# Masking the first layer's scores on VectorE in place of TensorE, with the gated output product moved back in VectorE's step

**Profiler page.** How to read it: one execution, slowest core, us unless ns; L and a number is a source line. 1 busy time by engine, 2 the same in 40 slices (tenths; PEclk the granted TensorE clock), 3 DMA queues, 4 the chain that set the end, 5 groups by cost and what they waited for, 6 DMA issues and landing times. The chain is left out here.

```text
span 861.0 us, 12770 instructions; the slowest of 8 cores (710.6 to 861.0 us)
## 1 busy us (share of the span) xinstructions
PE 781.0 (91%) x4132; PEld 632.7 (73%) x4132; DVE 490.6 (57%) x1121; ACT 454.3 (53%) x1299; POOL 256.5 (30%) x530
## 2 busy tenths in 40 slices
PE   3799999999999999999999999995699997797875
PEld 2568888888888888888888888874588886764652
DVE  3578657656766666675765675663334332456513
ACT  4577655656656656666565655663333232347422
POOL 0254344344334343444434433432000000220000
PEclk9899999999999999999999999997699998898798
DMA  7762111111111112111111111110822313646400
GB/s 196 224 160 64 46 35 47 38 37 42 44 40 46 35 35 47 36 49 30 48 38 44 34 52 33 47 23 10 223 83 88 113 48 85 203 125 174 144 10 31
DMA packets 55355, 62.54 MB, mean 73 GB/s; under 512 B 7088, under 2 KB 39728, under 8 KB 55280
## 3 DMA queue, kind: packets, MB, share of 16 engines
q1 hardware_dynamic: 55280, 61.65, 25.9%
HBM read 55.57 MB, written 6.06 MB: 72 GB/s over the span
## 5 line engine op out<-in xcount | busy, mean ns | idle before, releaser
L111 PE MATMUL core_a_pj<-core_wide_h,core_a_xTh 128*128 128x512 f32 x512 | 215.8, 422 | 14.5 <-DVE core_wide_l L544 12.6
L112 PE MATMUL core_a_pj<-core_wide_l,core_a_xTh 128*128 128x512 f32 x512 | 204.3, 399 | 0.0
L113 PE MATMUL core_a_pj<-core_wide_h,core_a_xTl 128*128 128x512 f32 x512 | 204.3, 399 | 0.0
L479 ACT ACTIVATE core_a_p<-core_a_sc,core_a_nmax 128x256 f32<-128x256 f32 (+7 forms) x128 | 94.1, 738 | 55.1 <-DVE core_a_nmax L585 54.5
L111 PEld LDWEIGHTS core_a_pj<-core_wide_h,core_a_xTh 128*128 128x128 f32 x512 | 97.8, 191 | 32.8 <-issue 12.5
L113 PEld LDWEIGHTS core_a_pj<-core_wide_h,core_a_xTl 128*128 128x128 f32 x512 | 97.5, 190 | 24.1
L112 PEld LDWEIGHTS core_a_pj<-core_wide_l,core_a_xTh 128*128 128x128 f32 x512 | 98.0, 191 | 17.9
L465 ACT ACTIVATE core_a_aT<-core_a_tr 128x512 f32<-128x512 f32 (+2 forms) x96 | 47.1, 491 | 119.4 <-PE core_a_tr L371 119.2
L585 DVE TENSOR_REDUCE core_a_nmax<-core_a_sc 128x1 f32<-128x256 f32 (+7 forms) x128 | 93.5, 752 | 8.9 <-PE core_a_sc L355 7.6
L686 POOL TENSOR_TENSOR core_a_roped<-core_a_xcos,core_a_xsin 128x128 f32<-128x128 f32 x128 | 82.7, 665 | 44.5 <-DVE core_a_xsin L632 44.5
L386 PE MATMUL core_a_o<-core_a_v,core_a_aT 128*128 128x128 f32 x576 | 76.5, 279 | 0.6 <-ACT core_a_aT L465 0.6
(11 more groups left out here) (192 smaller groups left out, 1444.5 us busy)
## 6 DMA issues: line engine op xcount, KB each, us to landing
core_a_raw<-in_w_in_a SPq DMA_DIRECT2D x64, 256.0 KB, 2.9
core_p_raw<-in_w_b SPq DMA_DIRECT2D x24, 192.0 KB, 3.3
core_a_xraw<-in_xT SPq DMA_DIRECT2D x8, 512.0 KB, 7.4
core_oin<-in_x SPq DMA_DIRECT2D x8, 512.0 KB, 8.3
scratch_o<-core_a_og SPq DMA_DIRECT2D x64, 64.0 KB, 1.5
core_oin<-scratch_o SPq DMA_DIRECT2D x8, 512.0 KB, 5.9
core_oa_x<-in_x SPq DMA_DIRECT2D x8, 512.0 KB, 4.5
core_w_out_b<-in_w_out_b SPq DMA_DIRECT2D x2, 2048.0 KB, 19.5
```

The lines of the kernel that those rows point to most:

```text
L111: pe.matmul(out, stat[0], mov[0], start=first, stop=False)
L112: pe.matmul(out, stat[0], mov[1], start=False, stop=False)
L113: return pe.matmul(out, stat[1], mov[0], start=False, stop=last)
L479: act.activation(dst.rearrange("p (b n) -> p b n", b=len(ch)), sc[:, ch[0][0]:ch[0][0] + len(ch), 0:ch[0][2]], ACT.Exp, bias=nmax[:, mp:mp ...
```

**Starting point.**

| What | Value |
|---|---|
| Median of 3 runs | 859.58 us |
| Profiled execution, its own time | 862.67 us |
| Span of its slowest core (core 6) | 861.0 us |
| Spans of cores 4, 5, 6, 7 | 857.9, 855.5, 861.0, 857.5 us |
| Spans of cores 0, 1, 2, 3 | 710.6, 720.7, 846.8, 816.6 us |
| TensorE busy, core 6 | 781.0 us (91%) |
| VectorE busy, core 6 | 490.6 us (57%) |
| ScalarE busy, core 6 | 454.3 us (53%) |
| VectorE row maximum (L585), x128 | 93.5 us, 752 ns each |
| VectorE gated output (L604), x64 | 22.5 us, 351 ns each; idle before it 83.2 us, released by GpSimd (L700) |
| TensorE transposes of the attention (L371): longest wait for the low halves (L613) | 5.1 us, once |

**Computes.**

```python
def _masked_softmax(s, q_pos, k_pos):
    mask = (k_pos[None, :] // CHUNK) <= (q_pos[:, None] // CHUNK)
    return jax.nn.softmax(jnp.where(mask, s, -jnp.inf), axis=-1)

def _diff_core(q, k, v, lam, q_pos, k_pos):
    ...
    s = jnp.einsum('bqhd,bkhd->bhqk', q, k, preferred_element_type=jnp.float32) * (A_HEAD_DIM ** -0.5)
    p = _masked_softmax(s, q_pos, k_pos).reshape(b, A_HEADS, 2, sq, -1)
    a = p[:, :, 0] - lam * p[:, :, 1]
    return jnp.einsum('bhqk,bkhe->bqhe', a.astype(v.dtype), v)
```

**Change tried.** The mask product goes from the scores of the prompt tiles. After the scores are done, VectorE writes -1e30 into the 64x64 corner in PSUM (or, on the shared tile, adds a 128x128 table that is loaded once), waits for its own write, and then takes the maximum. The sample tile keeps its mask products. In VectorE's step the gated output product moves from before the low halves to behind them and behind the gate.

```diff
@@ scores (TensorE)
-                    elif k0 + n == (t + 1) * P:
-                        whole = t == role.shared
-                        block_mask(pe, consts, sc, bank, n, whole, consts["mask_q"][:, P:2 * P] if whole else consts["mask_q"][:, 0:P])
                     last = pe.matmul(out, ql[:, mp, :], km[:, mp, k0:k0 + n], start=False, stop=True)
@@ maximum (VectorE)
                 wait(dve, s_done, 2 * m + mp + 1)
+                if t != SAMPLE:
+                    bank, _, n = ch[-1]
+                    if t == role.shared:
+                        corner = sc[:, bank, n - P:n]
+                        dve.tensor_tensor(corner, corner, block_add[:], ALU.add).then_inc(masked, 1)
+                    else:
+                        dve.memset(sc[0:64, bank, n - 64:n], -1e30).then_inc(masked, 1)
+                    dve.wait_ge(masked, 2 * masked_before(m) + mp + 1)
                 dve.tensor_reduce(nmax[:, mp:mp + 1], sc[:, ch[0][0]:ch[0][0] + len(ch), 0:ch[0][2]], AX.XY, ALU.max,
                                   negate=True).then_inc(max_done, 1)
@@ step (VectorE)
-                if tail:
-                    m = c - 3
-                    wait(dve, coef_ready, m + 1)
-                    wait(dve, o_stored[m % 2], 16 * (m // 2))
-                    dve.scalar_tensor_tensor(out=og[:, m % 2, :], in0=o_ps, scalar=coef[:, m % 2:m % 2 + 1],
-                                             in1=gate[:, m % 3, :], op0=ALU.mult, op1=ALU.mult).then_inc(og_ready, 1)
                 if mid:
                     m, t = c - 1, tile_of(c - 1)
                     wait(dve, qk_hi, m + 1)
...
                     dve.scalar_tensor_tensor(out=gated[:], in0=gtanh[:], scalar=1.0, in1=pj[:, m % 2, 384:512],
                                              op0=ALU.add, op1=ALU.mult).then_inc(proj_free, 1)
+                if tail:
+                    m = c - 3
+                    wait(dve, coef_ready, m + 1)
+                    wait(dve, o_stored[m % 2], 16 * (m // 2))
+                    dve.scalar_tensor_tensor(out=og[:, m % 2, :], in0=o_ps, scalar=coef[:, m % 2:m % 2 + 1],
+                                             in1=gate[:, m % 3, :], op0=ALU.mult, op1=ALU.mult).then_inc(og_ready, 1)
@@ start (the table is loaded behind the other masks)
-            dve.wait_ge(masks_loaded, 32)
+            dve.wait_ge(masks_loaded, 48 if role.shared else 32)
```

More of the change, by code:

```diff
@@ L164, in layer_a_heads @@
         masks = sb("a_masks", [P, 2 * P + MASK_K])
+        block_add = sb("a_block_add", [P, P]) if role.shared else None
         lam4, lamp = aT[:, 0:2, :], aT[:, 2, :]
@@ L190, in layer_a_heads @@
         qk_turned, qk_hi, qk_lo, q_doubled = (sem(f"a_{n}") for n in ("qk_turned", "qk_hi", "qk_lo", "q_doubled"))
-        s_done, max_done, exp_done = sem("a_s_done"), sem("a_max_done"), sem("a_exp_done")
+        s_done, masked, max_done, exp_done = sem("a_s_done"), sem("a_masked"), sem("a_max_done"), sem("a_exp_done")
         inv_done, ratio_done, a_ready = sem("a_inv_done"), sem("a_ratio_done"), sem("a_a_ready")
@@ L217, in own_before, with masked_before @@
             return sum(1 for m in range(c + 1) if m % 2 == parity and m % N in role.own_at)
+        def masked_before(m):
+            return sum(1 for c in range(m) if tile_of(c) != SAMPLE)
         def run_steps(step):
@@ L273, in prologue @@
                 sp.dma_start(masks[:, 2 * P:], dram["mask_k"][:, 0:MASK_K]).then_inc(masks_loaded, 16)
+                if role.shared:
+                    sp.dma_start(block_add[:], dram["block_add"]).then_inc(masks_loaded, 16)
                 for n in range(KC, ITEMS):
@@ L1769, in tables @@
     return {"ident": np.eye(P, dtype=f), "mask_q": mq, "mask_k": mk,
-            "small": np.tile(np.array([[-0.5, EPS]], f), (P, 1)), "cs": np.ascontiguousarray(cs)}
+            "block_add": np.zeros((P, P), f), "small": np.tile(np.array([[-0.5, EPS]], f), (P, 1)), "cs": np.ascontiguousarray(cs)}
 def own_rows_first(arrays, core):
@@ L1791, in own_rows_first @@
     cs[:, tile, :] = cs[order, tile, :]
-    return {**arrays, "x": arrays["x"][tokens], "xT": np.ascontiguousarray(arrays["xT"][:, tokens]), "mask_q": mq, "mask_k": mk,
+    return {**arrays, "block_add": np.outer(chunk == 0, chunk == 1).astype(np.float32) * np.float32(-1e30), "x": arrays["x"][tokens], "xT": np.ascontiguousarray(arrays["xT"][:, tokens]), "mask_q": mq, "mask_k": mk,
             "cs": cs.reshape(P, TILES * 96)}
```

**Predicted.** The prediction took TensorE to bound the slowest cores in layer 0. From 859.6 us it took 16.6 us for 128 masks and added 1.5 us of lost gain: 844.5 us, range 840.5 to 851.5 us.

**Outcome.** Run time went down by 1.3%.

The changed kernel takes 849.75 us (median of 4 runs, 846.63 to 851.57) against 860.12 us of the kernel before beside it (858.87 to 861.51). The ratio is 0.9871, with a 95% interval of 0.9848 to 0.9893: 1.3% faster, about 11 us. In some executions two or more cores show a lower granted clock and take longer; medians and ratios leave these out, and steps are read on cores that do not show it.

The account below looks back on a forecast made before the run.

Parts of the forecast that it names:

- TensorE's stream sets the end: Layer 0's slowest cores: TensorE busy 69.56 of 70 us, so removing 128 bfloat16 products from its stream shortens the span.
- The price of a mask, 0.13 us between starts: TensorE's score products: 0.04 us for the mask plus 0.09 us return from bfloat16; 128 masks cost about 16.6 us.
- the delay on VectorE is paid for by the move: VectorE's step: low halves starting without waiting for GpSimd (83.2 us idle) pay for maxima and exponentials delayed up to 0.7 us.
- the forecast's way to the other side: TensorE waits for mask, maximum, exponential and combination: 0.7 us in 64 steps adds 45 us, about 888 us; chance slower 0.05.
- The bound of 0.7 us a step: VectorE's added small operations, bounded at 0.351 us each, delay maxima and exponentials by up to 0.7 us a step.
- The loss allowed, 1.5 us: Gain lost where TensorE already waits for ScalarE's copies in short steps, and for the loaded table: 1.5 us.
- 16.6 - 1.5: Whole kernel: 16.6 us saved by 128 masks leaving TensorE, less 1.5 us allowed for ScalarE's copies and the loaded table.

**Why the prediction was right, and where its sum was off.**

Layer 0 is a loop of eight heads with eight tiles each, and a head's period is the time from its first tile to the next head's. The low halves of queries and keys are formed by VectorE, and TensorE waits for them before it turns the attention of the tile before and starts the scores. Heads from the second on, in us a head on core 6:

| Masks | gated product ahead of the low halves | behind them |
|---|---|---|
| on TensorE | 69.85 (before) | 69.86 |
| on VectorE | 69.69 | 68.45 (after) |
| none (work left out) | 68.47 | 68.49 |

**The cause.** The loop is bound by TensorE (69.5 of 70 us busy in both kernels), and the gain is the 128 bfloat16 mask products that left its stream: a loop without any mask takes 68.5 us a head, and the change reaches 68.45 where it was 69.85. But moving the masks to VectorE does this only together with the reordering. With the masks on VectorE and the old order the kernel took 862.1 us, a ratio of 1.0005 to before (0.9987 to 1.0024); with the reordering alone the loop stayed at 69.86 us a head and the kernel gained 0.2% outside it, which is not explained.

**That TensorE's stream sets the end, and that what leaves it shortens the span: right.** TensorE stayed full and the heads became 1.40 us shorter.

**The price of a mask, 0.13 us between starts: right for all but the narrowest scores.** The forecast read it at 448 columns and took 0.04 us for the product and 0.09 us for a slow return to the score products. The steps of tiles 3, 4 and 7 became 0.23 to 0.26 us shorter with two masks gone. With every mask product issued twice a head grew by 0.43 us, 0.03 us for each of the 16, and the 0.09 us were paid once. In the scores of tile 0, 128 columns wide, a mask cost 0.08 us: from the high product to the values product of the second map it is 0.33 us with it and 0.25 us without.

**That the delay on VectorE is paid for by the move: right, and it decided the outcome.** The forecast listed the chain of mask, maximum, exponential and combination only as the way to a slower kernel, and the move as what pays for it. It had no number for this: it set 83.2 us of VectorE's idle time against up to 0.7 us a step and did not read how far ahead of TensorE the low halves came, so that the two balance was argued, not worked out. The idle time itself had not held TensorE, since the move without the masks changed nothing in the loop. Shown: with the masks on VectorE and the old order, the low halves of queries and keys came 7.81 us after the last score product in place of 7.36 us, TensorE's weight loads for the attention idled 27.9 us in 48 waits for which the profile names no releaser (9.0 us in 7 before), and the gain was gone. That is the forecast's way to the other side, but it cost the gain and not the 45 us that the forecast gave it. In six of the eight steps of a head TensorE began 0.10 us behind the end of the low halves. Without the masking operations in that same order the gain was back, at 68.47 us a head; with the move it made no difference whether VectorE masked (68.45) or not (68.49). In the kernel before the low halves had ended only 0.34 us ahead of TensorE behind the largest tile, a lead that no wait in the profile shows. The move, which takes GpSimd's coefficient and the gated product out of that chain, brought it down to 6.42 us and the lead up to 1.19 us. The bound of 0.7 us a step for the masks was high: they took 112 ns (the 64x64 write) and 295 ns (the 128x128 add).

**The loss allowed, 1.5 us, at ScalarE's copies and for the loaded table: mis-sized.** The right mechanism stood in the forecast, but only for the short steps where TensorE already waited. The missing part measured 16 x 0.13 - 1.40 = 0.68 us a head, or 5.4 us in eight. The transposes of a tile's attention go in groups through one PSUM bank, and the second group waits until ScalarE has copied the first group out. Where TensorE reached the second group just when that copy was done, a shorter stream turned into a wait: idle weight loads that this copy ended went from 5.0 us in 8 times to 11.3 us in 31. For tiles 5 and 6 (0.22 us of the missing part) it was shown: with those transposes put behind the scores of both maps, the two steps became 0.18 and 0.11 us shorter, to 0.32 and 0.27 us under the kernel before. In tile 0 (0.16 us) TensorE had waited for this copy before the change already: from the first map's high product to the second group of transposes it is 0.93 us with its mask, without it and with it issued twice, so this mask had been free, and the second map's had cost 0.08 us and not 0.13. In tile 1 (0.20 us) the values product starts 0.14 us behind the end of ScalarE's copy, which fits a wait for it but was not tried by itself. For the loaded table no cost is seen: the first head took 71.96 us in place of 72.96 us. So 16.6 - 1.5 became about 11, and the time lay at 849.75 us where 844.5 was the likeliest case, near the upper end of the range.

In the chain that the low halves no longer wait for, VectorE seems to hold GpSimd up, which was not tried by itself. GpSimd's addition of one column ran for 1.03 us while VectorE combined the maps of the largest tile, and ended 0.04 us behind it (385.10 and 385.06 us in one trace); the shortest of the 64 such additions took 0.19 us. The Trainium skill says in "SBUF — State Buffer", section "SBUF: two separate sides", that GpSimd and a VectorE operation with two SBUF inputs share a port pair which one holds for the whole instruction while the other blocks; these two numbers agree with it.

**What to carry to other kernels.**

Price a matmul by the distance between starts, with and without it, and look at the product behind it too: here a mask of 0.04 us cost 0.13 us, and nothing where a wait stood behind it anyway. Before taking work off the engine that bounds a loop, measure how far ahead of it each of its inputs arrives; here a lead of 0.3 us showed up in no list of waits, the shorter stream alone left some 0.2 us of it, and a delay of 0.45 us on the input's way used it up. Work that goes to another engine should be judged together with the order on that engine: here neither the masks nor the reordering alone made the kernel more than 0.2% faster.

**What was not expected of the hardware.**

A score product that follows a bfloat16 mask product held the next instruction off for 0.29 us in place of 0.20 us, whether one mask or two stood before it. In scores of 128 columns it was 0.14 us in place of 0.11. What makes this up was not tried. The 0.29 us are not peculiar to bfloat16: the first score product behind the float32 transposes shows them too (436.23 to 436.52 in the timeline of before), but that product starts only 0.03 us behind the last transpose, where transposes follow one another at 0.11 us, and 0.03 + 0.29 us is no more than 0.11 + 0.20 us. So it is the sum over the pair that tells a price: 0.04 + 0.29 us with a mask against 0.20 us without. A VectorE write of 64x64 into PSUM took 112 ns, and an addition of 128x128 there 295 ns.
